# Gathering an expert group's tokens as high and low one-pass products in place of fp32 products

## What was changed

`xn` is split once per layer into `xn_high` (a cast on ScalarE, ahead of its share of the scale and shift) and `xn_low` (a subtraction on VectorE, ahead of the router's arithmetic). `sel` becomes fp32r. Each gather then makes 32 fp32r products, high and low, in place of 16 fp32 ones. Other users of `sel` read it as fp32. The DMA scratch is set to 4096 bytes so that the two new tiles fit.

```diff
+        xn_high = sb("xn_high", [P, TT, D], F32R)
+        xn_low = sb("xn_low", [P, TT, D], F32R)
...
-        sel = sb("sel", [P, TT, P])
+        sel = sb("sel", [P, TT, P], F32R)
...
                 pe.wait_ge(sel_ready, g + (5 * layer + 1))
                 for k in range(KC):
-                    for t in range(TT):
-                        last = pe.matmul(ps[:, bank if k // 4 else 0, (k % 4) * P:(k % 4 + 1) * P], xn[:, t, k * P:(k + 1) * P], sel[:, t, :],
-                                         start=(t == 0), stop=(t == 1))
+                    for i, part in enumerate((xn_high, xn_low)):
+                        for t in range(TT):
+                            last = pe.matmul(ps[:, bank if k // 4 else 0, (k % 4) * P:(k % 4 + 1) * P], part[:, t, k * P:(k + 1) * P],
+                                             sel[:, t, :], start=(i == 0 and t == 0), stop=(i == 1 and t == 1))
...
-                    last = pe.matmul(ps[:, 7, SEQ:SEQ + PER_GROUP], sel[:, t, :], own_gates[:, t, :], start=(t == 0), stop=(t == 1))
+                    last = pe.matmul(ps[:, 7, SEQ:SEQ + PER_GROUP], sel[:, t, :].bitcast(F32), own_gates[:, t, :],
+                                     start=(t == 0), stop=(t == 1))
...
+                pe.wait_ge(xn_low_s, TT * (layer + 1))
                 gather(layer, 0, 3)
...
                 square_and_root(stage)
+                for t in range(TT):
+                    act.wait_ge(xn_ready, TT * stage + t + 1)
+                    act.copy(xn_high[:, t, :], xn[:, t, :]).then_inc(xn_high_s, 1)
                 h_of(stage, h_all, False)
...
                 split_low(dve, m0 + LEAD - 1)
+                for t in range(TT):
+                    dve.wait_ge(xn_high_s, TT * layer + t + 1)
+                    dve.tensor_tensor(xn_low[:, t, :], xn[:, t, :], xn_high[:, t, :].bitcast(F32), ALU.subtract).then_inc(xn_low_s, 1)
                 find_slots(layer)
...
-    nc = bacc.Bacc("TRN2", target_bir_lowering=False, num_devices=1)
+    nc = bacc.Bacc("TRN2", target_bir_lowering=False, num_devices=1, dynamic_dma_scratch_size=4096)
```

More of the change, by code:

```diff
@@ L249, in trunk_kernel @@
         sel_ready, sel_turned, sel_t_s = sem("sel_ready"), sem("sel_turned"), sem("sel_t_s")
+        xn_high_s, xn_low_s = sem("xn_high_s"), sem("xn_low_s")
         gates_done, scores_by_expert = sem("gates_done"), sem("scores_by_expert")
@@ L630, in group @@
                             for t in range(TT):
-                                last = pe.transpose(ps[:, 7, t * P:(t + 1) * P], sel[:, t, :], ident)
+                                last = pe.transpose(ps[:, 7, t * P:(t + 1) * P], sel[:, t, :].bitcast(F32), ident)
                             last.then_inc(sel_turned, 1)
```

## The program it belongs to

```python
def _grouped_moe(h, router_w, router_b, w_gate_up, w_down):
    scores = jax.nn.sigmoid((t @ router_w).astype(jnp.float32))
    ...                                   # one group of 4 experts per token, the 2 best inside it
    for e in range(N_EXPERTS):
        gu = t @ w_gate_up[e]
        hid = jax.nn.silu(gu[:, :D_EXPERT]) * gu[:, D_EXPERT:]
        y = y + gates[:, e:e + 1] * (hid @ w_down[e])

# around it, for layer i:
h = _rmsnorm(x, norm_g[i, 1]) * (1 + sc2) + sh2
x = x + g2 * _grouped_moe(h, router_w, router_b, moe_w_gate_up[i], moe_w_down[i])
```

## Where the time went without the edit

| | |
|---|---|
| time, 3 runs | 1176.05, 1176.45, 1176.74 us |
| span of the profiled execution | 1175.5 us |
| TensorE (PE) busy | 1081.4 us, 92% |
| VectorE (DVE) busy | 925.0 us, 79% |
| ScalarE (ACT) busy | 695.5 us, 59% |
| chain that ended last, by engine | PE 71%, DVE 12%, issue 8%, ACT 5% |
| of it, the gather's products (line 520) | 3% |

### One profiled run, no edit

How to read it: one execution, slowest core, us unless ns; L and a number is a source line. 1 busy time by engine, 2 the same in 40 slices (tenths; PEclk the granted TensorE clock), 3 DMA queues, 4 the chain that set the end, 5 groups by cost and what they waited for, 6 DMA issues and landing times.

```text
span 1175.5 us, 14618 instructions
## 1 busy us (share of the span) xinstructions
PE 1081.4 (92%) x5448; PEld 905.2 (77%) x5448; DVE 925.0 (79%) x843; ACT 695.5 (59%) x611; POOL 258.2 (22%) x144
## 2 busy tenths in 40 slices
PE   2899999898999999999969989999799999999995
PEld 2897885776887887878748887988588878788784
DVE  6788575566989989899855687585779898998988
ACT  3644465444767776667645453444467776677665
POOL 0875343210003003030002377442000030300300
PEclk9999999897999999999979999999999999999998
DMA  9857787471988988889845656656449898898981
GB/s 386 350 235 302 309 318 305 177 286 39 374 329 314 360 326 335 324 321 363 313 161 195 272 227 257 259 202 236 179 175 369 316 329 337 322 372 304 338 335 57
DMA packets 46838, 332.21 MB, mean 283 GB/s; under 512 B 5184, under 2 KB 5440, under 8 KB 7104
## 3 DMA queue, kind: packets, MB, share of 16 engines
q1 hardware_dynamic: 46784, 331.48, 73.8%
HBM read 330.41 MB, written 1.05 MB: 282 GB/s over the span
## 4 chain that ended last, share of the span: by engine, by line
PE 71%; DVE 12%; issue 8%; ACT 5%; POOL 2%; DMA 1%; DVEq 0%; SPq 0%; ACTq 0%; POOLq 0%
PE ps L586 22%; PE ps L391 20%; PE ps L608 11%; PE ps L413 8%; DVE w_low L283 3%; PE ps L520 3%; ACT w_high L277 2%; DMA ring<-stream_dram 1%; PE ps L595 1%; PE ps L486 1%; POOL ada_acc L1014 1%; DVE ada_acc L1099 1%; PE ps L370 1%; POOL area L1025 1%; PE ps L538 1%
## 5 line engine op out<-in xcount | busy, mean ns | idle before, releaser
L283 DVE TENSOR_TENSOR w_low<-ring,w_high 128x2048 fp32r<-128x2048 f32 x262 | 623.7, 2396 | 122.3 <-ACT w_high L277 120.2
L277 ACT CAST w_high<-ring 128x2048 fp32r<-128x2048 f32 x262 | 499.5, 1913 | 210.6 <-PE ps L391 67.7
L1014 POOL TENSOR_TENSOR ada_acc<-ada_acc,ring 128x1024 f32<-128x1024 f32 x40 | 113.1, 2829 | 298.5 <-DVE ada_acc L1099 147.3
L586 PE MATMUL ps<-w_high,h_high 128*128 128x512 f32 x512 | 161.1, 396 | 2.3 <-DVE w_low L283 1.6
L586 PE MATMUL ps<-w_low,h_high 128*128 128x512 f32 x512 | 158.2, 390 | 0.0
L586 PE MATMUL ps<-w_high,h_low 128*128 128x512 f32 x512 | 157.9, 390 | 0.0
L1060 POOL TENSOR_TENSOR x<-x,scratch 128x512 f32<-128x512 f32 x12 | 15.4, 1304 | 505.5 <-DVE scratch L1433 505.5
L586 PEld LDWEIGHTS ps<-w_high,h_low 128*128 128x128 f32 x512 | 96.1, 188 | 20.5
L586 PEld LDWEIGHTS ps<-w_low,h_high 128*128 128x128 f32 x512 | 96.1, 188 | 20.4
L586 PEld LDWEIGHTS ps<-w_high,h_high 128*128 128x128 f32 x512 | 93.5, 188 | 22.8 <-DVE w_low L283 2.4
L413 PE MATMUL ps<-h_high,w_high 128*128 128x256 f32 x320 | 91.3, 285 | 3.7 <-ACT area L776 3.7
(11 more groups left out here) (198 smaller groups left out, 1516.6 us busy)
## 6 DMA issues: line engine op xcount, KB each, us to landing
ring<-stream_dram SPq DMA_DIRECT2D x310, 1024.0 KB, 5.7
rows<-gate_bias_dram SPq DMA_DIRECT2D x4, 512.0 KB, 8.7
x<-x_dram SPq DMA_DIRECT2D x1, 1024.0 KB, 7.1
out_dram<-xn SPq DMA_DIRECT2D x2, 512.0 KB, 2.6
area<-decay_dist_dram SPq DMA_DIRECT2D x1, 512.0 KB, 13.4
rows<-final_g_dram SPq DMA_DIRECT2D x1, 512.0 KB, 4.9
const<-const_dram SPq DMA_DIRECT2D x1, 384.0 KB, 12.6
area<-mix_w_dram SPq DMA_DIRECT2D x1, 256.0 KB, 4.2
```

Source lines behind the costliest of these rows:

```text
L277: act.copy(w_high[:, m % SPLIT], ring[:, n % RING]).then_inc(high_ready, 1)
L283: dve.tensor_tensor(w_low[:, m % SPLIT], ring[:, n % RING], w_high[:, m % SPLIT].bitcast(F32), ALU.subtract).then_inc(low_ready, 1)
L586: last = pe.matmul(ps[:, 2 * (e % 2) + h, :], a[:, k, 0:P], w[:, m % SPLIT, kc, h * 512:(h + 1) * 512], start=(k == 0 and i == 0), stop=(k ...
L1014: pool.tensor_tensor(acc, acc, ring[:, ADA_OF[job, kp] % RING, 1, :], ALU.add).then_inc(ada_pool, 1)
```

## On the chip

The kernel now needs 0.56% more time.

The changed kernel takes 1184.03 us in the median of four runs (1180.45, 1184.0, 1184.05, 1184.4), beside 1176.6 us for the kernel before. The ratio is 1.0056, with a 95% interval of 1.0041 to 1.0072: 0.56% slower, which is 6.6 us of 1176.6 us (the two medians themselves lie 7.4 us apart).

What follows compares the result with a forecast made beforehand. TensorE's fp32 weight loads were taken to pace the looped gathers, a serial chain from router to choice to gather the first ones; 0 + 0.87 + 1.87 = 2.7 us of loss gave 1179.2 us, range 1168 to 1184.

Steps and rivals of the forecast that it cites:

- The looped gathers win nothing: Eight gathers inside the expert loop: fp32r stays bound by its loads, near 112 ns each, so a term of 0.
- The split delays the router by 0.87 and 1.87 us: VectorE's subtractions, about 2.35 us, make the router's first copy later by 0.87 us in layer 0, 1.87 in layer 1.
- the forecast of 2.7 us: Whole kernel: the summed loss, 0 for the gathers plus router delays of 0.87 and 1.87 us.
- ScalarE's casts mostly fall into its wait: ScalarE, before the router: its two casts mostly fall into its wait for the turned tokens; no time added.
- The same holds for the first gathers: First gather of each layer: bound by its loads like the looped ones, wins nothing, a term of 0.
- The opposite case: All gathers: fp32r loads overlap better, products spaced by columns; 16 us less, net about 1163 us; chance of faster 0.22.
- its 70 ns per product: Gathers in the faster case: about 70 ns instead of 112 per product, 1.3 us for each of eight gathers.
- The upper tail: Gathers: a one-pass product of so few columns could run slower than an fp32 pass; no size or separate chance given.

## Afterwards

### Why the prediction was right in direction and too small in size

The main cause is twofold, and both parts lie at the first gather of each layer. The split on VectorE (the two subtractions per layer that make `xn_low`) delays the router: with the split kept and all gathers in fp32 the kernel lost 0.28%, 3.3 us, of which its trace shows 3.1 us in the two stages of router, gathers and experts. And the one-pass products of 128 columns in the first gather are followed by a clock that stays at 1.2 GHz beyond the gather's end, so that much of the first expert granule (1 MB of weights) runs at half speed. In the traces this costs 2.6 to 2.7 us over both layers; with the one-pass products alone, without the subtractions, the whole kernel lost 0.44%, 5.2 us. Together the two measured 0.56%, 6.6 us, less than the sum of 0.72%, but within the two intervals (0.16 to 0.41% and 0.27 to 0.61%).

- **The looped gathers win nothing: right.** The prediction read from the rows that an fp32 product of 128 columns and one of 4 columns both take 112 ns, so that the load sets the pace, and that an fp32r load lasts as long (192 ns). After the change 32 loads take 3.57 us, again 112 ns each. With only the two first gathers put back to fp32 and eight of ten left fp32r, the kernel took 1179.71 us (1.0033), the same within the intervals as with all ten in fp32 (1179.28 us, 1.0028). The Trainium skill, page "TensorE: Matmul & The Clock Gate", section "LDWEIGHTS (loading the stationary operand)", gives the time of a load as its columns / 1.2 ns, whatever the rows, which for 128 columns makes an estimate of 107 ns. The 112 ns between loads at 2.4 GHz are near it; at 1.2 GHz the traces show 0.21 us, for fp32 and fp32r alike, and there the measurement decides.
- **The split delays the router by 0.87 and 1.87 us: right in place, nearly right in size.** The trace shows 0.69 and 1.68 us at the router's first copy. With the split alone the kernel lost 3.3 us (interval 1.9 to 4.8 us), and the forecast of 2.7 us lies inside. The difference of 0.2 us per layer comes from adding up whole records, which on VectorE overlap by 0.07 to 0.08 us each.
- **ScalarE's casts mostly fall into its wait: right.** In layer 0 the router's score products start as early as before, 3.60 us after the stage's first product; in layer 1 they start 0.39 us later (3.27 us after it, before 2.88 us), which is hidden behind the subtractions where these are made.
- **"The same holds for the first gathers", a term of 0: wrong, and the step that failed.** It priced the first gathers by the spacing of their products, and the spacing did stay as it was at either level of the clock (112 ns, and 0.21 us at 1.2 GHz). What it left out is that the clock itself comes back later behind these products. With the fp32 gather the clock was back at 2.4 GHz 5.7 and 5.4 us after the gather's first product, near its end; with the one-pass products of 128 columns 11.3 and 9.8 us after it. The clock stayed at 1.2 GHz through the windows 284.6 to 291.3 us and 861.5 to 868.2 us, in which products of 512 columns were spaced 0.42 us instead of 0.23. The reverse was made too: with each block of columns streamed twice in three quarters of the first gather's products, more work at nearly the same spacing, the loss fell from 0.56% to 0.33% (1179.61 us), and from 0.44% (1180.72 us) to 0.04% (1176.62 us) where the subtractions were left out, with the clock up inside the gather. That it is not the longer wait of TensorE ahead of the gather is shown by the split alone, where the wait is at least as long (3.77 and 3.84 us, in the changed kernel 3.22 and 3.84 us) and the clock rises in time. That a plain fp32 product gives the array more columns than a one-pass product in the same slot, and that this is why the clock rises behind it, fits these runs but is argued, not shown. The same page, section "Part 1: The HAM clock gate (the "warmup" mystery)", says that the clock depends on how busy TensorE has been of late and names two states, 1.2 and 2.4 GHz. The traces agree on the two levels. On "busy" they add that the busy time of the profile's rows does not tell: TensorE was busy for 5.31 us of a low window before and for 5.32 us of the same window with the one-pass products alone, and only in the first did the clock then rise.
- **The opposite case, a saving of 16 us by products spaced by their columns:** it did not occur at any level of the clock. No row of the kernel before gave its 70 ns per product. The upper tail was put down to one-pass products that run slower than fp32; they do not. That the time, 1184 us, landed at the upper end of the range is luck: nothing in the prediction's sum or in its rivals foresaw the clock.

What stays open is the rest of the loss. In the stages with the changed code the traces show 5.2 us of the changed kernel's 6.6, and 2.9 us of the 5.2 us that the one-pass products cost alone; one subtraction per layer costs 0.8 us there, near the 0.7 us by the rows, where the whole kernel lost 1.9 us. The remainder is not in these stages of the one trace of each kernel; elsewhere the code is the same, and the clock is low at different moments from execution to execution. The mean granted clock of the timed runs goes the same way for the largest remainder: 0.966 over the four runs with the products alone, 0.974 over the twelve with the columns doubled. Whether the change moves those other low stretches or they fall by chance, the runs do not show. The changed kernel alone spans 1180.45 to 1184.4 us.

### What to carry to other kernels

Before you replace fp32 products by one-pass ones, look whether columns or loads set their spacing: compare a product of few columns with one of many. If it is the loads, the passes saved are not time saved. And in a stretch at the low clock, right after a serial piece, look at the granted clock behind the new products: in the traces here it stayed at 1.2 GHz into the work behind the first gather all four times that this was made of one-pass products of 128 columns throughout. Any operand split that the new products need has to be placed where its engine idles, not between the last heavy work and a chain of small dependent steps.

### What the runs showed of the hardware that was not expected

- An fp32r product of 128 columns with a fresh load takes 112 ns at 2.4 GHz and 0.21 us at 1.2 GHz, one of 256 columns 0.12 and 0.21 us: doubling the columns costs almost nothing where each product has a load of its own.
- TensorE's rows can show it busy without a gap while the clock stays low. In the changed kernel it was busy from the gather's first product on, and the clock stayed at 1.2 GHz for 11.3 us in layer 0 and 9.8 us in layer 1; the window 284.6 to 291.3 us is busy for 6.70 of 6.70 us. In the same gather with doubled columns the clock was at 2.4 GHz after 3.4 and 2.8 us.
- Adding useless columns to products that are already limited by their loads made the whole kernel 4.1 us faster (1180.72 to 1176.62 us, ratios 1.0044 and 1.0004). The two traces show 2.7 us of it in the stages where the columns were added.
